# A transformer layer on eight cores: adaLN rows summed from small units in the projection stage, unmasked last level of the chunk inverses, interleaved index logits

### What does this kernel compute?

```python
def reference(x, c, w_ada, ...):
    sh1, sc1, g1, sh2, sc2, g2 = jnp.split(jax.nn.silu(c) @ w_ada[l] + b_ada[l], 6, axis=-1)
    h = modulate(rms(x), sh1, sc1)
    aq, akv, iq, ik, iw, bq, bk, bv, bz, ba, bb = jnp.split(h @ w_in[l], offsets, axis=-1)
    ya = dsa_attention(...)    # keys picked by top_k of sum_h iw_h * relu(iq_h . ik)
    yb = gated_deltanet(...)
    x = x + g1 * (jnp.concatenate([ya, yb], -1) @ w_out[l])
    h = modulate(rms(x), sh2, sc2)
    x = x + g2 * peer(h, w_query[l], sub_keys[l], u_tab[l], v_tab[l])

def gated_deltanet(...):
    ...
    T = lax.linalg.triangular_solve(eye + Lmat, eye, left_side=True, lower=True, unit_diagonal=True)
    ...
    # then one step after another over the chunks, with a carried state
```

### What was edited?

All four adaLN rows are now computed in the projection stage, on VectorE alone. Their weights are laid out as 32 units (row, block of 256 columns, half of the 8 slices) of 512 KB; GpSimd only issues the loads into three slots, and VectorE adds four slices of 256 columns per unit: three units ahead of the scores, five ahead of the convolutions, four after each of the first six convolutions. No row work is left in the levels of the inverses and on GpSimd. Eight of the 32 halvings move from behind the last projection jobs to the levels 0 to 3 of the first pair; the selection of the keys moves from the first pair to the second. At the last level of the inverses TensorE multiplies the lower left 64x64 quarter of the unmasked matrix (64 rows, 64 result rows) in place of the masked 128x128 one, and the copies and subtractions take 64 partitions; GpSimd makes no mask for that level (48 in place of 56). The 16 matmuls of the index logits (64 rows each) are issued so that neighbours use different halves of the partitions.

```diff
@@ -187,8 +182,8 @@
         ikd = relu[1].rearrange("p (t x n) -> p t x n", t=NT, x=2)
-        r = Region(RCV + KC * HALF)
-        g2_slot = r.take(KC, G2_W)
+        r = Region(RT2)
+        row_slots = [r.take(KC // 2, ROW_W) for _ in range(3)]
         RK = r.at
...
@@ -660,49 +648,36 @@
-        def row_weigh_dve(dve, step, n, kc):
-            w = weights(dve, ROWS0 + n)
-            if n == kc == 0:
+        def row_unit_dve(dve, step, u):
+            r, block, x = u // 8, u // 2 % 4, u % 2
+            acc = rows[:, r, block * ROW_W:(block + 1) * ROW_W]
+            if u == 0:
                 dve.wait_ge(rows_in, 16)
-            ins = dve.scalar_tensor_tensor(out=row_half(n), in0=w[:, kc, :], scalar=c_sb[:, kc:kc + 1],
-                                           in1=row_half(n), op0=ALU.mult, op1=ALU.add)
-            if kc < KC - 1:
-                step(ins)
-            else:
-                ins.then_inc(row_sum, 1)
-        def gate2_pool(pool, step):
-            pool.wait_ge(bg_in, 16)
-            pool.wait_ge(ada_mm, STAGES)
-            for n, src in enumerate(gate2_segs):
-                if n:
-                    pool.wait_ge(g2_sum, n)
-                if n == 1:
-                    pool.wait_ge(first_mm, 5)
-                    pool.memset(rows[:, 0:ROW_G2, :], 0.0).then_inc(rows_clear, 1)
-                if n == 2:
+            dve.wait_ge(unit_in[u % 3], 16 * (u // 3 + 1))
+            for i in range(KC // 2):
+                kc = KC // 2 * x + i
+                ins = dve.scalar_tensor_tensor(out=acc, in0=row_slots[u % 3][:, i, :], scalar=c_sb[:, kc:kc + 1],
+                                               in1=acc, op0=ALU.mult, op1=ALU.add)
+                if i < KC // 2 - 1:
+                    step(ins)
+                else:
+                    ins.then_inc(row_sum, 1)
+            dve.wait_ge(row_sum, u + 1)
+        def row_units_pool(pool):
+            for u in range(UNITS):
+                if u == UNITS // 4:
                     pool.wait_ge(proj_mm, KV0)
                     pool.memset(raw[:, H4:, 0:HIST], 0.0).then_inc(raw_pad, 1)
-                pool.dma_start(g2_slot, src).then_inc(g2_in, 16)
-                acc = rows[:, ROW_G2, n * G2_W:(n + 1) * G2_W]
-                pool.wait_ge(g2_in, 16 * (n + 1))
-                for kc in range(KC):
-                    step(pool.tensor_scalar(g2_slot[:, kc, :], g2_slot[:, kc, :], c_sb[:, kc:kc + 1], None, ALU.mult))
-                    ins = pool.tensor_tensor(acc, acc, g2_slot[:, kc, :], ALU.add)
-                    if kc < KC - 1:
-                        step(ins)
-                    else:
-                        ins.then_inc(g2_sum, 1)
+                if u >= 3:
+                    pool.wait_ge(row_sum, u - 2)
+                pool.dma_start(row_slots[u % 3], w_rows[u]).then_inc(unit_in[u % 3], 16)
         def row_pe(pe, n):
-            if n < N_ROWS:
-                pe.wait_ge(row_sum, n + 1)
-            else:
-                pe.wait_ge(g2_sum, (D // G2_W // 2) * (n - N_ROWS + 1))
+            pe.wait_ge(row_sum, UNITS // 8 * (n + 1))
             if n >= 2:
...
@@ -810,10 +785,12 @@
         CUTS = 2 * KEY_BITS
-        CUTS_AFTER = {n: 1 for n in range(1, KV0)}
-        CUTS_AFTER.update({KV0 + n: 2 for n in range(16)})
+        CUTS_AFTER = {2: 1, 3: 2}
+        CUTS_AFTER.update({KV0 + n: 2 for n in range(6)})
         CUTS_AFTER.update({KV0 + 6: 1, KV0 + 7: 0})
-        assert sum(CUTS_AFTER.values()) == CUTS
+        CUTS_AFTER.update({KV0 + n: 1 for n in range(8, 16)})
+        LEVEL_CUTS = 2
+        CUTS_LATE = CUTS - sum(CUTS_AFTER.values())
         assert sum(m for n, m in CUTS_AFTER.items() if n <= KV0 + 6) == KEY_BITS
...
@@ -906,6 +882,17 @@
             return 2 * LEVELS * p + 2 * l + x + 1
+        MASKS = LEVELS - 1
+        LOW = slice(P // 2, P)
+        def n_us(p, l, x):
+            return 2 * MASKS * p + 2 * l + x + 1
+        def masked_of(p, l, x):
+            return upper_s[x][(MASKS * p + l) % 2]
...
@@ -1009,12 +996,8 @@
                     step(dve.memset(state, 0.0))
-                if p == 0 and LEVELS - SELECT_PARTS <= l < LEVELS:
-                    selected_dve(dve, step, l - LEVELS + SELECT_PARTS)
-                if l < LEVELS:
-                    at = ROWS_STEP * (LEVELS * p + l - ROWS_FROM)
-                    for i in range(max(at, 0), min(at + ROWS_STEP, KC * N_ROWS)):
-                        row_weigh_dve(dve, step, i // KC, i % KC)
+                if p == 1 and l < SELECT_PARTS:
+                    selected_dve(dve, step, l)
                 for x in range(2):
...
@@ -1026,8 +1009,9 @@
                         dve.wait_ge(d_invx, n_mask(p, l - 1, x))
-                        dve.tensor_tensor(even_cols(inv[x], l), even_cols(inv[x], l),
-                                          packed(bank(2 * x)[:, HP // 2:HP], l), ALU.subtract).then_inc(d_invx, 1)
+                        o = LOW if l == MASKS else slice(0, P)
+                        dve.tensor_tensor(even_cols(inv[x][o, :], l), even_cols(inv[x][o, :], l),
+                                          packed(bank(2 * x)[o, HP // 2:HP], l), ALU.subtract).then_inc(d_invx, 1)
                         if l < SMALL_L:
...
@@ -1110,9 +1094,9 @@
                 act.wait_ge(d_pre, 3 * c + 1)
-                if c == 1:
-                    act.wait_ge(g2_sum, D // G2_W)
+                if c == 0:
+                    act.wait_ge(row_sum, UNITS)
                 elif c == 2:
...
@@ -1137,10 +1121,14 @@
             def level_x(p, l):
+                first = CUTS - CUTS_LATE + LEVEL_CUTS * (LEVELS * p + l)
+                for i in range(first, min(first + LEVEL_CUTS, CUTS)):
+                    cut_act(act, i)
                 for x in range(2):
                     if 1 <= l < LEVELS:
                         act.wait_ge(d_n1, n_step(p, l, x))
-                        act.activation(n1[x], bank(2 * x)[:, 0:HP // 2], ACT.Copy).then_inc(d_n1s, 1)
+                        o = LOW if l == MASKS else slice(0, P)
+                        act.activation(n1[x][o, :], bank(2 * x)[o, 0:HP // 2], ACT.Copy).then_inc(d_n1s, 1)
                     if l > SMALL_L:
...
@@ -1173,10 +1161,10 @@
             for p in range(PAIRS):
-                for l in range(LEVELS):
+                for l in range(MASKS):
                     for x in range(2):
-                        c, n = 2 * p + x, n_mask(p, l, x)
-                        masked = upper_s[x][(LEVELS * p + l) % 2]
+                        c, n = 2 * p + x, n_us(p, l, x)
+                        masked = masked_of(p, l, x)
                         if l == 0:
...
@@ -1247,12 +1235,18 @@
                 for x in range(2):
-                    masked = upper_s[x][(LEVELS * p + l) % 2]
                     if l == 0:
                         continue
                     pe.wait_ge(d_invx, n_mask(p, l - 1, x))
-                    if l < LEVELS:
-                        pe.wait_ge(d_us, n_mask(p, l, x))
+                    if l == MASKS:
+                        for h in range(H4):
+                            ins = pe.matmul(bank(2 * x)[LOW, h * HALF_P:(h + 1) * HALF_P],
+                                            upper[(2 * p + x) % 4][0:HALF_P, hcol(h)][:, LOW],
+                                            inv[x][0:HALF_P, hcol(h)][:, 0:HALF_P], start=True, stop=True)
+                        ins.then_inc(d_n1, 1)
+                    elif l < LEVELS:
+                        masked = masked_of(p, l, x)
+                        pe.wait_ge(d_us, n_us(p, l, x))
                         for h in range(H4):
...
@@ -1275,8 +1269,12 @@
                         at = HP // 2 + h * HALF_P
-                        ins = pe.matmul(bank(2 * x)[:, at:at + HALF_P], invT[(2 * p + x) % 4][:, hcol(h)],
-                                        n1[x][:, h * HALF_P:(h + 1) * HALF_P], start=True, stop=True)
+                        if l == MASKS:
+                            ins = pe.matmul(bank(2 * x)[LOW, at:at + HALF_P], invT[(2 * p + x) % 4][LOW, hcol(h)][:, LOW],
+                                            n1[x][LOW, h * HALF_P:(h + 1) * HALF_P], start=True, stop=True)
+                        else:
+                            ins = pe.matmul(bank(2 * x)[:, at:at + HALF_P], invT[(2 * p + x) % 4][:, hcol(h)],
+                                            n1[x][:, h * HALF_P:(h + 1) * HALF_P], start=True, stop=True)
                     ins.then_inc(d_dx, 1)
...
@@ -1911,6 +1909,9 @@
+        UNITS_EARLY = 3
+        UNITS_AT = (8, 12, 16, 20, 24, 28, 32, 32, 32)
         @block.scalar
...
@@ -1960,15 +1961,17 @@
                     pe.wait_ge(ikT_out, 2)
-                    for i in range(IDX_HEADS):
-                        if i >= 2:
-                            pe.wait_ge(idx_relu, i - 1)
-                        lo = IDX_DIM * (i % 2)
+                    for f in range(2):
+                        if f:
+                            pe.wait_ge(idx_relu, 2)
```

(68 more changed lines are left out.)

### What did one profiled run look like?

One profiled execution on the slowest core, in us unless ns is written; L12 is line 12 of the kernel. 1 busy time (PEld: TensorE's weight loads), 2 busy tenths in 40 slices (PEclk: granted clock), 3 DMA queues, 4 the chain that ended last, 5 costly groups with the idle time before them and its releaser, 6 DMA issues.

```text
span 918.2 us, 9326 instructions; the slowest of 8 cores (907.2 to 918.2 us)
## 1 busy us (share of the span) xinstructions
PE 731.2 (80%) x3114; PEld 463.1 (50%) x3114; DVE 501.8 (55%) x1106; ACT 329.0 (36%) x740; POOL 345.7 (38%) x383
## 2 busy tenths in 40 slices
PE   2589999999797999899999778576675757486766
PEld 1486644545497999896758633232222323132222
DVE  0652642434269888974427295564737474654434
ACT  3423687769733444224423213131211212031111
POOL 5003675577534564620001335332243314242320
PEclk9699999999867999899999979978787879799799
DMA  8994501300500332234045999999999999999995
GB/s 233 329 272 151 171 24 46 111 28 24 182 2 4 110 132 92 74 103 156 1 142 186 315 334 332 335 339 338 329 339 336 331 331 336 340 335 332 335 329 204
DMA packets 43842, 193.79 MB, mean 211 GB/s; under 512 B 4818, under 2 KB 5074, under 8 KB 26387
## 3 DMA queue, kind: packets, MB, share of 16 engines
q0 software_dynamic: 19952, 138.68, 45.0%
q1 hardware_dynamic: 23844, 54.53, 18.2%
HBM read 192.67 MB, written 0.52 MB: 210 GB/s over the span
## 4 chain that ended last, share of the span: by engine, by line
PE 31%; DMA 27%; DVE 12%; POOL 12%; issue 12%; ACT 4%; another core or an unknown queue 1%; POOLq 0%; DVEq 0%; ACTq 0%
DMA arena<-uv_tab,idx 22%; PE pair L1758 10%; POOL arena L693 6%; DMA arena<-w_ada 5%; POOL own_rows L694 4%; PE pair L1278 4%; PE pair L1257 4%; PE pair L1712 2%; DVE own_rows L668 2%; PE pair L1580 2%; PE pair L1533 1%; PE pair L1498 1%; DVE arena L1867 1%; PE pair L1309 1%
## 5 line engine op out<-in xcount | busy, mean ns | idle before, releaser
L1758 PE MATMUL pair<-arena,diag 128*128 128x512 f32 x512 | 267.1, 679 | 120.1 <-ACT diag L1788 120.1
L1682 POOL DMA_INDIRECT arena<-uv_tab,idx x126 | 135.6, 1076 | 337.9 <-PE pair L1758 217.3
L1758 PEld LDWEIGHTS pair<-arena,diag 128*128 128x128 f32 x512 | 107.7, 218 | 278.8 <-ACT diag L1788 159.4
L1867 DVE CUSTOM_DVE_ANT_0 arena<-arena 128x1024 f32<-128x1024 f32 x128 | 155.8, 1224 | 158.4 <-DMA arena<-uv_tab,idx 158.3
L1995 PE MATMUL pair<-arena 128*128 128x512 f32 (+1 forms) x368 | 141.7, 544 | 0.0
L1788 ACT ACTIVATE diag<-ident,act 128x128 f32<-128x128 f32 x128 | 45.5, 396 | 198.7 <-DVE act L1854 189.4
L1195 POOL TENSOR_TENSOR arena<-arena,level 128x512 f32<-128x512 f32 x56 | 79.0, 1432 | 80.7 <-PE pair L1257 57.0
L1995 PEld LDWEIGHTS pair<-arena 128*128 128x128 f32 x368 | 64.8, 192 | 69.8 <-issue 69.8
L737 DVE SCALAR_TENSOR_TENSOR arena<-arena,conv_sb 128x1024 f32<-128x1024 f32 (+1 forms) x36 | 36.1, 1003 | 63.3 <-ACT arena L755 62.4
L693 POOL TENSOR_SCALAR arena<-arena,c_sb 128x128 f32<-128x128 f32 x64 | 51.1, 799 | 48.0 <-DMA arena<-w_ada 42.5
L1257 PE MATMUL pair<-arena 128*128 128x64 f32 x384 | 52.2, 290 | 11.2 <-DVE arena L1029 6.3
(11 more groups left out here) (302 smaller groups left out, 943.2 us busy)
## 6 DMA issues: line engine op xcount, KB each, us to landing
arena<-w_in SPq DMA_DIRECT2D x6, 2048.0 KB, 11.4
arena<-w_ada SPq DMA_DIRECT2D x6, 2048.0 KB, 8.1
arena<-w_mod SPq DMA_DIRECT2D x8, 1024.0 KB, 33.0
arena<-w_query SPq DMA_DIRECT2D x4, 2048.0 KB, 9.9
arena<-x SPq DMA_DIRECT2D x2, 2048.0 KB, 15.9
arena<-w_ada POOLq DMA_DIRECT2D x8, 512.0 KB, 5.1
arena<-w_out SPq DMA_DIRECT2D x2, 2048.0 KB, 8.4
arena<-uv_tab,idx POOLq DMA_INDIRECT x126, 26.0
```

Source lines behind the costliest of these rows:

```text
L1682: pool.indirect_dma_start(out=ring[j % RING], out_offset=None, in_=uv_tab[:, :], in_offset=row).then_inc(row_in[j % RING], 16)
L1758: ins = pe.matmul(bank(hf), diag[j % 4][:, :], uv[:, D + hf * HALF:D + (hf + 1) * HALF], start=(j == 0), stop=(j == NJ - 1))
L1867: dve.tensor_tensor_reduce(out=junk[j % 2], in0=uv[:, 0:D], in1=h2, scale=1.0, scalar=0.0, op0=ALU.mult, op1=ALU.add, accum_out=dots[:, j: ...
```

### How fast was the old version?

| | |
|---|---|
| time, median of 3 (lowest to highest) | 918.76 us (918.54 to 919.05) |
| profiled execution: its time, span of its slowest core | 919.96 us, 918.2 us |
| spans of the 8 cores | 907.2 to 918.2 us |
| TensorE matmul busy | 731.2 us (80%) |
| VectorE busy | 501.8 us (55%) |
| GpSimd busy | 345.7 us (38%) |
| ScalarE busy | 329.0 us (36%) |
| chain that ended last, by engine | PE 31%, DMA 27%, DVE 12%, POOL 12%, issue 12%, ACT 4% |
| one pass of a halving, L846, ScalarE | 32 of 1143 ns mean |
| GpSimd L693, L694 | 64 of 799 ns and 64 of 593 ns mean |
| mask multiplications L1195, GpSimd | 56 of 1432 ns mean |

### Did it help?

Slower: a run takes 1.0% more time than it did.

The changed kernel takes 927.93 us (median of 4, 926.95 to 930.61) against 918.9 us before (918.54 to 919.18): ratio 1.0103, 95% interval 1.008 to 1.0126. It is 9 us slower; 12.5 us faster was forecast. In some executions of a kernel the cores of one die, or of both, show a lower granted clock and the time is longer: ratios and intervals leave such executions out, medians do not.

A forecast was written before the change was run, and what follows sets the result against it. TensorE was taken to bound the projections, VectorE and TensorE the delta rule. Gains of 2.5, 7, 4 and under 1 us, less 1 for halvings, summed to 12.5 us: 906 us forecast from 918.9, 80% range 896 to 915.

The forecast's parts named there:

- The eight halvings among the levels cost 1 us: First pair of chunks in the delta rule: eight halvings moved among its levels cost 1 us.
- The first pair gains by losing row sums and selection: Delta rule: first pair without row sums and selection, with the smaller last level of four pairs, gives 4 us.
- The row units fit between the convolutions and cost nothing: Projections: 128 VectorE additions, 0.5 to 0.6 us each, about 70 us, fit barely beside the convolutions at no cost.
- The prediction's case for slower: Projections: overfilled VectorE or late bias rows make ScalarE hold them up some 15 us, about 922 us; slower 0.07.
- 2.5 us from an earlier copy of the last job: End of projections: last job is copied sooner with half the halvings ahead of it gone, gaining about 2.5 us.
- 7 us in the levels, VectorE being full: Delta rule: most of TensorE's 8.7 us idle is waits behind a full VectorE, so 7 us come back.
- The index logits: The matmuls of the index logits: a gain of under 1 us.

The follow-up runs named there:

- both edits: Changed kernel with the eight halvings back in the projections and row units five after each of the first four convolutions, four after the fifth: 906.2 us, ratio 0.9842.
- both edits and the masks back: The kernel with both edits, its last level of the inverses masked as before the change (128x128 matrices, 56 masks on GpSimd): 907.2 us, ratio 0.9848.
- the two last kernels of the table: Changed kernel with one late halving per level, levels 0 to 7: 927.5 us; kernel before with only the key selection moved to the second pair: 951.2 us, no ratio.

### Why was the prediction wrong?

The main cause of the loss is the move of eight halvings (each a pass of ScalarE over the 1024 scores, in the search for the top 256 keys) into the levels of the first pair of chunks, the steps in which the inverses are doubled. The prediction gave them 1 us. With them alone put back into the projections the kernel took 910.5 us in place of 927.9 (ratio to the kernel before 0.990, interval 0.987 to 0.994, in place of 1.010), and the first pair of chunks 39.5 us in place of 60.5. TensorE's waits for ScalarE's copies in that pair fell with it from 9.4 to 0.4 us (median of the cores).

Point by point:

- **"The eight halvings among the levels cost 1 us": this step failed, by 20 us.** The prediction gives no reason for the 1 us; ScalarE's low share in that stretch (10.9 of 34 us busy before) suggests that they fit. But ScalarE's copy of each level's product stands between TensorE's two multiplications, and the halvings stood ahead of the copies in the program's order. Level 0 has no copy, so its two halvings and the two of level 1 ran as four in a row; the copy came at 263.7 us for products ready at 258.5, and TensorE waited 5.65 us. A halving is 1.9 us. The same eight placed one by one, in seven levels of the pair and once more behind them, still cost 14 us (first pair 53.9 us).
- **The clock more than doubled the price, and the prediction left it out.** Without halvings in the levels TensorE is idle for 1.6 us of the first pair and runs 9.5 us of it at the half clock (1.2 GHz); with two per level it is idle for 10.3 us and at the half clock for 43.8 us. So 8.7 of the 21 us are waits (10.3 less 1.6), and the other 12.3 are, for the most part, the same matmuls at half speed. Of the 34.3 us more at the half clock, 25.6 are not these waits, and work of 25.6 us at half speed is 12.8 us longer than at full speed (an estimate). The 16 matmul instructions of a level take 3.4 to 3.7 us at 1.2 GHz and 1.7 to 2.0 us at 2.4 GHz. The Trainium skill, page "TensorE: Matmul & The Clock Gate", section "What's actually happening", says that a gate passes only half of the array's clock pulses when it has been idle; the records agree, since each half-clock stretch of the first pair, on every core, begins within a wait of TensorE or at most 2.6 us behind one. Nothing was run that changes the clock with the waits kept, so this split is read from the traces, not tested by itself.
- **"The first pair gains by losing row sums and selection": right in direction, far too small.** With the halvings out of the way it gained 15 us (54.8 to 39.5), not the less than 4 us forecast, and with five row units after each convolution besides, the kernel took 906.2 us. That this is the 906 us forecast for the change is luck: a gain almost four times the 4 us forecast made up for projections that ended 9.7 us later in place of 2.5 earlier. The kernel before ran 33.2 us of that pair at the half clock, and the prediction took that pace as given. With only the selection of the keys moved in the kernel before, the pair took 44.9 us, but the next pairs lost the same 10 us while VectorE still carried row sums there. It takes both moves.
- **"The row units fit between the convolutions and cost nothing": the size was nearly right, the conclusion wrong.** The 128 additions for the adaLN rows took 62.0 us, 485 ns each, where about 70 us at 0.5 to 0.6 us each was forecast. But an average per convolution says nothing on the last unit's deadline. ScalarE's preparation of chunk 0 writes over a slot of the row weights and waits for the last unit: 8.8 us, and TensorE behind it 5.5 us. The projections ended 8.4 us later (median of the cores), with 10.2 us of the half clock in them and none before. The prediction's case for slower, in which overfilled VectorE makes ScalarE hold up the projections, was this, at about half the 15 us named there. With five units after each convolution, so that the last comes earlier, and the halvings back, TensorE's wait fell from 5.5 to 1.5 us (median of the cores). On one core the projections then ended at 239.2 us in place of 248.2, on another, which still waited 4.0 us, at 249.5; the kernel took 906.2 us, 4 less than with the halvings alone put back. With five units alone the wait fell to 1.7 us (4.9 on one core, where it had moved to the key norms behind the units in VectorE's order), but the projections ended no earlier at a lower granted clock, and its executions spread from 925.3 to 971.8 us. So for the changed kernel itself this second cause is seen in the trace and not confirmed by a time.
- **"2.5 us from an earlier copy of the last job": not seen.** After TensorE's last projection instruction the first level still began 3.8 us later, 4.3 before: in place of the late copy, VectorE's last convolution and two transposes held it.
- **"7 us in the levels, VectorE being full": right in size for the later pairs.** They fell from 112.3 to 103.4 us, and to 106.8 us with the halvings back. The smaller last level has little part in it: with its masks put back they took 107.0 us in place of 106.7, and the kernel 907.2 us in place of 906.2, within the intervals. That the row sums made the rest is argued, as no run put them alone back.
- **The index logits** gave nothing: 5.0 us of matmuls, 4.9 before.

The sum of the stages: +8.4 (projections), +5.7 (first pair: 15.3 gained, 21.0 lost), -8.9 (later pairs), which makes +5.2. The experts' first gather starts 6.7 us later, and the medians of the cores' spans in the profiled executions differ by 5.3 (915.5 to 920.8). The medians of the times, each set by its slowest core, differ by 9.0; that remainder wasn't traced.

### What carries over to other kernels?

Before giving an engine with a low busy share more work, find which of its instructions stand between two steps of the critical engine, and put the filler in another stage, or behind them in program order (which no run here tried). Eight fillers of 1.9 us, 15.4 us of work on an engine that was mostly idle, cost 21 us when two stood ahead of the 0.4 us copies in each of four levels, and 14 us when they stood one by one. A stage in which TensorE ran at the half clock is not a measure of the room in it, since with its waits removed the full clock came back, and a level's matmuls took 1.7 to 2.0 us in place of 3.4 to 3.7. Work that fits on average still has a deadline: list who waits for its last piece, and what buffer it shares.

### What did the runs show of the hardware that was not expected?

A few short waits went with a low clock over a long stretch: with TensorE idle for 1.6 us in the first pair of chunks the half clock lasted 9.5 us, with 6.3 us idle it lasted 32.7 us, with 10.3 us idle 43.8 us. The total of the waits alone does not set it: with 1.3 us idle, in the kernel with both edits and the masks back, it lasted 15.3 us, with 3.2 us, in the kernel before with the selection moved, 10.8.

In four kernels (halvings put back, row units earlier, both, and both with the masks back) six of the eight cores were granted a clock of 0.8125 for a good part of the dense projections, 38 to 75 us of them with both edits, and the other two, of one die, for 15 us. The kernel before, the kernel after and the two last kernels of the table show none of it. With both edits the median end of the projections was 248.1 us; the two cores with 15 us of it ended at 239.2 and 249.5, so it is not the only thing that sets the end. The times of these four kernels may be a few microseconds above what they would be without it; whether the kernel before was slowed likewise in the same comparison (920.9 in place of 918.9 us) no profile shows. The Trainium skill, page "TensorE: Matmul & The Clock Gate", section "Seeing it yourself", tells of a limiter that grants 13/16 of the clock once three cores of a die run dense matmuls. The level is the one in these records; the condition alone doesn't explain them, as all eight cores ran the same dense projections without it in the other profiles, and within one die two cores had 15 us of it and two 27 to 59. The four kernels ran on one chip and the two last of the table on another, so the chip may be what differs; no run settles it.
